# Stick-breaking units: scores copied out of PSUM at once, sums a step later, and one turning round for narrow units

## The chip, the core and the metric

The kernel runs on one core of a Trainium2 chip. The core has a matrix engine (TensorE, PE in the profile), VectorE (DVE), ScalarE (ACT), GpSimd (POOL), SyncE (SP) and 16 DMA engines. Each engine works through its own queue in order; they are tied to each other by semaphores. TensorE writes into PSUM, and VectorE and ScalarE read it there. The metric is the device time in microseconds (us), median of several runs; lower is better.

## What is computed

One inference step of a 2-layer decoder, for a prompt of 512 tokens and 8 samples of 8 tokens with 2048 cached keys each. Layer 0 runs two groups of attention heads side by side: mixer A (8 query heads, 2 key heads, a learned choice of keys, softmax) and mixer B, stick-breaking attention with 8 heads. Layer 1 is a differential attention, and both layers have a squared-ReLU MLP. The change concerns mixer B's prompt part, in fp32:

```python
def stick_breaking_attend(q, qpos, k, v, kpos):
    z = jnp.einsum('bthd,bshd->bhts', q, k) * dh ** -0.5
    strict = (kpos[None, :] < qpos[:, None])[None, None]
    log_stay = jnp.where(strict, jax.nn.log_sigmoid(-z), 0.0)
    shifted = jnp.concatenate([log_stay[..., 1:], jnp.zeros_like(log_stay[..., :1])], axis=-1)
    log_pass = lax.cumsum(shifted, axis=shifted.ndim - 1, reverse=True)
    weight = jnp.where(strict, jnp.exp(jax.nn.log_sigmoid(z) + log_pass), 0.0)
    o = jnp.einsum('bhts,bshd->bthd', weight, v)
```

In the kernel, with softplus(z) = max(z, 0) + log(1 + exp(-|z|)), the weight of a key is exp(z - sum of softplus(z) over this key and all later ones), so each row needs an absolute value, an exponential, a logarithm, a running sum from the right, a subtraction and another exponential.

## The kernel before

The prompt's attention of layer 0 is cut into 32 units: a unit is a pair of heads and a tile of 128 queries, with i + 1 key tiles of 128, where i runs 0, 1, 2, 3 and again (`unit_ab`). Units 0 to 15 are mixer A, units 16 to 31 mixer B. They go through a loop of 40 steps (`STEPS_AB`), written out in the same way on each engine; the step number is t = 8p + q. The same steps carry the samples' attention, in pairs of samples p: page keys in q = 0 to 4 (`keys_a`, `keys_b`), then the samples' softplus and softmax in q = 4 to 7, and in the next eight steps the turned weights (`turn_a`, `turn_b`) and the values (`values`, q = 4 to 7). Pages of 320 KB come by DMA into a ring of four slots, which TensorE frees. So steps 16 to 31 hold a mixer-B unit each, steps 16 to 20 and 24 to 28 page keys or new keys of the samples beside it, and steps 32 to 39 the last samples.

Of unit t, before the change:

- Step t, TensorE: `q_scores` (L646) writes both heads' scores into the two banks of `ps[0]` and adds the causal mask (L652). It waits (`read`) until VectorE is through with the scores of unit t - 1.
- Step t, ScalarE: `q_abs` (L1108) takes the absolute value out of PSUM, `q_log` (L1114, L1116) its exponential and logarithm.
- Step t, VectorE: `q_break`: softplus (L1538), one scan from the right for each head (L1542), and the difference (L1545), which reads `ps[0]` once more and writes into `sp_ab`. It stands behind the copy of the samples' keys (L1573, waits for this step's `keys_a`) and of their turned weights (L1601, waits for this step's `turn_b`).
- Step t + 1, ScalarE, first of all: `q_soft` (L1123), the exponential.
- Step t + 2, TensorE: `q_turn` transposes the weights tile by tile into `ps[1]` (L667), one round for each head, the first before the scores of the step and the second behind them. ScalarE copies each round out (`q_turn_out`, L1130), and the second round waits for the first one's copy. `q_sums` (L678) multiplies by the values at the step's end.
- Step t + 3, VectorE: `q_out` (L1550) takes the output.

Units of mixer A go the same way, with `q_max` (L1518, L1521) and `q_exp` (L1101) in place of the break, and L665 in place of L667.

On ScalarE a step is: exponential of unit t - 1, copy of the first round, absolute value, copy of the second round, turned weights of the samples (L1137), logarithm, keys of the samples (L1147), then in q = 4 the sample's absolute value and exponential (L1152, L1154), in q = 5 its logarithm (L1158) and the other mixer's exponential (L1162), in q = 7 the last exponential (L1167). On VectorE the sample's soft-plus (L1586) follows the break in q = 5, its scan comes in two halves around it in q = 6 (L1592), and the difference (L1596) opens q = 7.

## Time and profile before

| | us |
|---|---|
| Runs | 2201.99, 2200.22, 2200.10 |
| Median | 2200.22 |
| Profiled execution: time | 2190.5 |
| Profiled execution: span | 2188.8 |
| TensorE busy in the span | 1970.0 (90%) |
| VectorE busy | 736.9 (34%) |
| ScalarE busy | 422.4 (19%) |
| GpSimd busy | 267.6 (12%) |
| Mean DMA rate | 121 GB/s |

The profiled execution took 9.7 us less than the median of the timed runs. A row of the timeline gives the start in us from the span's start, the duration, the engine (PEld is TensorE's weight load), the line of the kernel, the operation and its operands with their shape, and in brackets how long the engine was idle before it and which instruction released it. The mixer-B units lie between 413 and 578 us of the span. The samples' last steps run to 629 us, where the output projection (L489) begins.

### The profile page before, as it was taken

What the parts mean: (1) busy time and instruction counts of PE and PEld (TensorE: products, weight loads), DVE (VectorE), ACT (ScalarE), POOL (GpSimd) and SP (SyncE); (2) the same over time, 40 slices, a digit from 0 to 9 for tenths busy, and PEclk for the clock granted to TensorE, in tenths of its full rate; (3) what the DMA queues carried; (4) which work ended last, traced back from release to release, by engine and by line L of the source; (5) the groups of instructions that cost most, each with busy time, mean ns of one, the idle gap of its engine ahead of it and who ended that gap; (6) DMA issues with size and microseconds to landing.
All of it is one profiled execution on the core that took longest, in us unless ns stands there. A gap on an engine that the chain in (4) does not pass through costs nothing.

```text
span 2188.8 us, 32301 instructions
## 1 busy us (share of the span) xinstructions
PE 1970.0 (90%) x11260; PEld 1426.0 (65%) x11260; DVE 736.9 (34%) x1603; ACT 422.4 (19%) x771; POOL 267.6 (12%) x482
## 2 busy tenths in 40 slices
PE   7899968877778999999999898688798999999996
PEld 5477524544566777777777674355576777777774
DVE  2489876555503311110000521577514111100002
ACT  1211024454403100000000300344513000000000
POOL 3002121221110000000000000233100000000000
PEclk9899977988789999999999999799999999999998
DMA  7111084876551222222222110899611222222221
GB/s 244 45 51 39 5 337 142 302 278 242 193 202 49 68 67 67 67 67 67 67 67 67 49 58 19 309 369 379 220 52 54 67 67 67 67 63 71 68 67 53
DMA packets 95092, 264.48 MB, mean 121 GB/s; under 512 B 13649, under 2 KB 20050, under 8 KB 94354
## 3 DMA queue, kind: packets, MB, share of 16 engines
q0 software_dynamic: 46560, 167.80, 22.6%
q1 hardware_dynamic: 44146, 88.86, 11.6%
q10 hardware_dynamic: 4288, 6.51, 0.9%
q8 instruction: 62, 1.02, 0.2%
q14 instruction: 36, 0.29, 0.0%
HBM read 255.30 MB, written 7.82 MB: 120 GB/s over the span
## 4 chain that ended last, share of the span: by engine, by line
PE 76%; DMA 6%; DVE 6%; issue 3%; ACT 3%; DVEq 3%; SPq 2%; ACTq 2%; POOLq 0%; POOL 0%; PEldq 0%
PE ps L489 60%; DMA arena<-in_kv_c 4%; PE ps L545 3%; DMA arena<-in_kv_ab 1%; SPq L348 1%; DVE arena L1310 1%; PE ps L729 1%; DVEq L1314 1%; ACTq L333 1%; PE ps L705 1%; PE ps L575 1%; DMA arena<-in_lambdas 1%; PE ps L665 1%; PE ps L715 1%; PE ps L646 1%
## 5 line engine op out<-in xcount | busy, mean ns | idle before, releaser
L489 PE MATMUL ps<-hs,wring 128*128 128x288 f32 x3520 | 869.9, 409 | 22.8 <-ACT hs L994 16.4
L489 PEld LDWEIGHTS ps<-hs,wring 128*128 128x128 f32 x3520 | 672.7, 192 | 216.2 <-issue 20.1
L489 PE MATMUL ps<-arena,wring 128*128 128x288 f32 x2048 | 500.5, 408 | 5.7 <-DVE arena L1344 5.7
L489 PEld LDWEIGHTS ps<-arena,wring 128*128 128x128 f32 x2048 | 391.0, 191 | 115.3 <-issue 6.6
L418 POOL DMA_DIRECT2D wring<-in_weights x170 | 90.1, 530 | 1346.5 <-PE ps L489 1345.2
L1342 DVE TENSOR_TENSOR arena<-arena,norm 128x576 f32 x64 | 48.5, 758 | 371.6 <-ACT arena L1013 365.2
L1299 DVE TENSOR_TENSOR norm<-norm 128x576 f32<-128x576 f32 x24 | 18.2, 759 | 448.6 <-ACT norm L1004 448.6
L1013 ACT ACTIVATE arena<-ps 128x576 f32 (+1 forms) x76 | 49.4, 650 | 527.3 <-PE ps L489 527.3
L1004 ACT ACTIVATE norm<-ps 128x576 f32<-128x576 f32 x32 | 20.8, 651 | 628.3 <-PE ps L489 628.3
L348 POOL DMA_DIRECT2D arena<-in_kv_ab x128 | 69.0, 539 | 312.7 <-PE ps L715 155.3
L1426 DVE TENSOR_SCALAR_CACHE_REDUCE arena<-arena,isel 128x1088 f32<-128x1088 f32 (+1 forms) x124 | 91.3, 793 | 4.9 <-issue 2.5
L348 POOL DMA_DIRECT2D arena<-in_kv_c x128 | 68.7, 536 | 169.5 <-PE ps L881 46.4
L545 PE MATMUL ps<-arena,hs 128*128 128x512 f32 (+1 forms) x160 | 72.7, 612 | 3.1 <-DVE arena L1327 2.4
L646 PE MATMUL ps<-arena 64*128 64x128 f32 (+3 forms) x128 | 30.3, 554 | 30.3 <-DVE wring L1545 28.6
L545 PEld LDWEIGHTS ps<-arena,hs 128*128 128x128 f32 (+1 forms) x160 | 29.1, 186 | 43.0 <-issue 38.8
L881 PE MATMUL ps<-arena 128*32 128x512 f32 (+1 forms) x320 | 36.0, 554 | 22.3 <-DMA arena<-in_kv_c 21.2
L1344 DVE TENSOR_TENSOR arena<-arena x64 | 48.5, 758 | 4.8
L758 PE MATMUL ps<-arena 128*32 128x128 f32 x1088 | 49.8, 303 | 0.0
L906 PE MATMUL ps<-arena 128*32 128x128 f32 x1088 | 33.8, 274 | 15.5 <-DMA arena<-in_kv_c 15.5
L755 PE MATMUL ps<-arena,norm 128*32 128x64 f32 x544 | 38.1, 240 | 9.9 <-DMA arena<-in_kv_ab 9.9
L665 PE MATMUL ps<-arena,wring 128*128 128x128 f32 x160 | 31.4, 336 | 17.2 <-ACT wring L1130 17.1
L1324 DVE TENSOR_TENSOR norm<-ps,cst 128x576 f32<-128x576 f32 x17 | 12.9, 758 | 97.6 <-PE ps L529 97.4
(237 smaller groups left out, 1747.1 us busy)
## 6 DMA issues: line engine op xcount, KB each, us to landing
wring<-in_weights POOLq DMA_DIRECT2D x174, 512.0 KB, 3.7
arena<-in_kv_ab SPq DMA_DIRECT2D x128, 320.0 KB, 5.2
arena<-in_kv_ab POOLq DMA_DIRECT2D x128, 320.0 KB, 6.4
arena<-in_kv_c SPq DMA_DIRECT2D x128, 256.0 KB, 4.9
arena<-in_kv_c POOLq DMA_DIRECT2D x128, 256.0 KB, 5.6
arena<-in_w_v_ab SPq DMA_DIRECT2D x1, 2592.0 KB, 24.2
xs<-in_x_t SPq DMA_DIRECT2D x4, 576.0 KB, 9.3
out_y_t<-xs SPq DMA_DIRECT2D x4, 576.0 KB, 2.8
```

Of the source, the lines that this page charges most:

```text
L348: eng.dma_start(kv_ring[:, slot, pp * width:(pp + 1) * width], source[v, ds(page, 1)].rearrange("o p x -> (o p) x")).then_inc(kv_landed[sl ...
L418: pool.dma_start(wring[:, slot], src.rearrange("p (k m) -> p k m", k=KD)).then_inc(w_landed[slot], 16)
L489: mm = pe.matmul(out[:, h * 512:h * 512 + TH], wring[:, slot, k], inp[:, b * KD + k, h * TH:(h + 1) * TH], start=(b == 0 and k == 0), stop ...
L545: mm = pe.matmul(out[0:m, 0:512], hs[:, k, t * P:t * P + m], w[:, k, 0:512], start=(k == 0), stop=(k == KD - 1))
L646: mm = pe.matmul(ps[0][:, s * 512:s * 512 + w], qk[rows, qc_, i * P:(i + 1) * P], qk[rows, kc_, 0:w], start=True, stop=(t < UNITS_A))
L665: mm = pe.matmul(ps[1][:, j * P:(j + 1) * P], tile, dg_a[u][:, s * P:(s + 1) * P], start=True, stop=True)
L755: pe.matmul(ps[3][r:r + 32, 512:576], pt_a[:, t * P + r:t * P + r + 32], row[:, 64 * o:64 * o + 64], start=False, stop=False)
L758: mm = pe.matmul(ps[3][32 * c:32 * c + 32, 576 + P * e:576 + P * (e + 1)], pt_b[:, t * P + 32 * c:t * P + 32 * c + 32], row[:, P * (c + 1) ...
L1013: act.activation(two(to), halves(ps[(o0 + j) % 2]), func, scale=scale).then_inc(dense_out, 1)
L1342: dve.tensor_tensor(u, u, rstd[:, 0:T], ALU.mult)
L1344: dve.tensor_tensor(u, u, u, ALU.mult).then_inc(relu_sq, 1)
L1426: dve.tensor_scalar(out[j], src[j], x, None, op, ALU.add, accum_out=cnt[:, j:j + 1])
```

## The change

- VectorE gets a new operation, `q_copy`, in step t: it copies the scores of unit t out of `ps[0]` into `sp_ab`, and this now releases the scores of unit t + 1 (`read`). ScalarE's `q_abs` waits for that copy and reads it.
- `q_break` of unit t moves to step t + 1, to the same place of VectorE's queue; it reads `sp_ab` and writes its result in place into the buffer of the logarithms. A new semaphore, `logs_done`, tells ScalarE of it.
- `q_soft` of unit t stays in step t + 1, but moves from the head of ScalarE's step to behind the samples' keys (L1147), ahead of the samples' softplus and exponentials.
- The turning stays in step t + 2, at the head of TensorE's step. For units with one or two key tiles (in both mixers) both heads are turned in one round, with one copy by ScalarE. For the others ScalarE's two copies stand together, ahead of `q_abs`.

```diff
--- before.py
+++ after.py
@@ -238,6 +238,7 @@
         tp_ab = wr0[:, 2048:4096].rearrange("p (r x) -> p r x", r=2)
         UNITS_A, UNITS_AB, STEPS_AB = 16, 32, 40
         ROT_A = 8
+        logs_done = sem("logs_done")
 
         sp_c = area(trc + 9216, 2048).rearrange("p (r x) -> p r x", r=2)
         dg_c = area(trc + 9216 + 2048, 256).rearrange("p (r x) -> p r x", r=2)
@@ -254,6 +255,14 @@
             if t < UNITS_A:
                 return AQ + c, AK, 0, c, i, t % 2, (i + 1) * P
             return BQ + c, BK + c, P + c * P, 4 + c, i, t % 2, (i + 1) * P
+
+        def heads_turned(t):
+
+            return [(0, 1)] if unit_ab(t)[4] <= 1 else [(0,), (1,)]
+
+        def rounds_to(t):
+
+            return sum(len(heads_turned(x)) for x in range(t))
 
         def uses_k0(p):
             return 4 * p - 2 if p else 0
@@ -652,25 +661,31 @@
                         pe.matmul(ps[0][:, s * 512 + i * P:s * 512 + w], C["ident"], C["strict"],
                                   start=False, stop=True).then_inc(ph["qk"], 1)
 
-            def q_turn(t, s):
+            def q_turn(t, r):
 
                 qc_, kc_, vc_, oc_, i, u, w = unit_ab(t)
-                if s == 0:
+                if r >= len(heads_turned(t)):
+                    return
+                if r == 0:
                     pe.wait_ge(ph["soft"], t + 1)
-                if 2 * t + s:
-                    pe.wait_ge(ph["turn_out"], 2 * t + s)
-                for j in range(i + 1):
-                    tile = sp_ab[:, u, s * 512 + j * P:s * 512 + (j + 1) * P]
-                    if t < UNITS_A:
-                        mm = pe.matmul(ps[1][:, j * P:(j + 1) * P], tile, dg_a[u][:, s * P:(s + 1) * P], start=True, stop=True)
-                    else:
-                        mm = pe.transpose(ps[1][:, j * P:(j + 1) * P], tile, C["ident"])
+                if t:
+                    pe.wait_ge(ph["turn_out"], rounds_to(t) + r)
+                elif r:
+                    pe.wait_ge(ph["turn_out"], r)
+                for n, s in enumerate(heads_turned(t)[r]):
+                    for j in range(i + 1):
+                        out = ps[1][:, n * w + j * P:n * w + (j + 1) * P]
+                        if t < UNITS_A:
+                            mm = pe.matmul(out, sp_ab[:, u, s * 512 + j * P:s * 512 + (j + 1) * P], dg_a[u][:, s * P:(s + 1) * P],
+                                           start=True, stop=True)
+                        else:
+                            mm = pe.transpose(out, qk[:, AQ + 2 * u + s, j * P:(j + 1) * P], C["ident"])
                 mm.then_inc(ph["turned"], 1)
 
             def q_sums(t):
 
                 qc_, kc_, vc_, oc_, i, u, w = unit_ab(t)
-                pe.wait_ge(ph["turn_out"], 2 * t + 2)
+                pe.wait_ge(ph["turn_out"], rounds_to(t + 1))
                 if t:
                     pe.wait_ge(ph["out"], t)
                 for j in range(i + 1):
@@ -1104,8 +1119,10 @@
             def q_abs(t):
 
                 *_, i, u, w = unit_ab(t)
-                act.wait_ge(ph["qk"], 2 * t + 2)
-                act.activation(qk[:, AQ + 2 * u:AQ + 2 * u + 2, 0:w], both(ps[0][:], w), ACT.Abs)
+                act.wait_ge(ph["read"], t + 1)
+                if t >= UNITS_A + 2:
+                    act.wait_ge(ph["turned"], rounds_to(t - 1))
+                act.activation(qk[:, AQ + 2 * u:AQ + 2 * u + 2, 0:w], both(sp_ab[:, u], w), ACT.Abs)
 
             def q_log(t):
                 *_, i, u, w = unit_ab(t)
@@ -1118,16 +1135,23 @@
             def q_soft(t):
 
                 *_, i, u, w = unit_ab(t)
-                act.wait_ge(ph["read"], t + 1)
-                z = both(sp_ab[:, u], w)
+                act.wait_ge(logs_done, t - UNITS_A + 1)
+                z = qk[:, AQ + 2 * u:AQ + 2 * u + 2, 0:w]
                 act.activation(z, z, ACT.Exp).then_inc(ph["soft"], 1)
 
-            def q_turn_out(t, s):
+            def q_turn_out(t, r):
                 *_, i, u, w = unit_ab(t)
-                act.wait_ge(ph["turned"], 2 * t + s + 1)
+                if r >= len(heads_turned(t)):
+                    return
+                act.wait_ge(ph["turned"], rounds_to(t) + r + 1)
                 if t >= 2:
                     act.wait_ge(ph["pv"], 2 * t - 2)
-                act.activation(tp_ab[:, u, s * 512:s * 512 + w], ps[1][:, 0:w], ACT.Copy).then_inc(ph["turn_out"], 1)
+                heads = heads_turned(t)[r]
+                if len(heads) == 2:
+                    act.activation(both(tp_ab[:, u], w), ps[1][:, 0:2 * w].rearrange("p (s x) -> p s x", s=2), ACT.Copy).then_inc(ph["turn_out"], 1)
+                else:
+                    at = heads[0] * 512
+                    act.activation(tp_ab[:, u, at:at + w], ps[1][:, 0:w], ACT.Copy).then_inc(ph["turn_out"], 1)
 
             def turn_a_out(p, g):
                 w = 512 if g < 4 else P
@@ -1168,14 +1192,11 @@
 
             for t in range(STEPS_AB):
                 p, q = t // 8, t % 8
-                if UNITS_A < t <= UNITS_AB:
-                    q_soft(t - 1)
                 if 2 <= t < UNITS_AB + 2:
                     q_turn_out(t - 2, 0)
+                    q_turn_out(t - 2, 1)
                 if UNITS_A <= t < UNITS_AB:
                     q_abs(t)
-                if 2 <= t < UNITS_AB + 2:
-                    q_turn_out(t - 2, 1)
                 if q < 5 and p:
                     turn_a_out(p - 1, q)
                 if UNITS_A <= t < UNITS_AB:
@@ -1184,6 +1205,8 @@
                     q_exp(t)
                 if q < 5 and p < 4:
                     keys_b_out(p, q)
+                if UNITS_A < t <= UNITS_AB:
+                    q_soft(t - 1)
                 if q == 4 and p < 4:
                     sample_abs(p)
                 if q == 5 and p < 4:
@@ -1513,7 +1536,7 @@
                 *_, i, u, w = unit_ab(t)
                 dve.wait_ge(ph["qk"], 2 * t + 2)
                 if t >= 2:
-                    dve.wait_ge(ph["turned"], 2 * t - 2)
+                    dve.wait_ge(ph["turned"], rounds_to(t - 1))
                 z = both(sp_ab[:, u], w)
                 dve.tensor_tensor(z, both(ps[0][:], w), pen_p[:, OFF[i]:OFF[i] + w].unsqueeze(1).broadcast_to([P, 2, w]),
                                   ALU.add).then_inc(ph["read"], 1)
@@ -1530,10 +1553,18 @@
                     op = dve.tensor_scalar(dg_a[u][:, s * P:(s + 1) * P], C["ident"], st_p[:, u, 4 + s:5 + s], None, ALU.mult)
                 op.then_inc(ph["soft"], 1)
 
+            def q_copy(t):
+
+                *_, i, u, w = unit_ab(t)
+                dve.wait_ge(ph["qk"], 2 * t + 2)
+                if t < UNITS_A + 2:
+                    dve.wait_ge(ph["turned"], rounds_to(t - 1))
+                dve.tensor_copy(both(sp_ab[:, u], w), both(ps[0][:], w)).then_inc(ph["read"], 1)
+
             def q_break(t):
 
                 *_, i, u, w = unit_ab(t)
-                e, z = qk[:, AQ + 2 * u:AQ + 2 * u + 2, 0:w], both(ps[0][:], w)
+                e, z = qk[:, AQ + 2 * u:AQ + 2 * u + 2, 0:w], both(sp_ab[:, u], w)
                 dve.wait_ge(ph["exp"], t + 1)
                 dve.scalar_tensor_tensor(e, z, 0.0, e, ALU.max, ALU.add)
                 dve.drain()
@@ -1541,8 +1572,8 @@
                     rev = qk[:, AQ + 2 * u + s, w - 1::-1]
                     dve.tensor_tensor_scan(rev, rev, rev, 0.0, ALU.add, ALU.bypass)
                 dve.drain()
-                dve.wait_ge(ph["turned"], 2 * t - 2)
-                dve.tensor_tensor(both(sp_ab[:, u], w), z, e, ALU.subtract).then_inc(ph["read"], 1)
+                dve.tensor_tensor(e, z, e, ALU.subtract).then_inc(logs_done, 1)
+                dve.drain()
 
             def q_out(t):
                 qc_, kc_, vc_, oc_, i, u, w = unit_ab(t)
@@ -1638,6 +1669,8 @@
                     chosen(t)
                 if t < UNITS_A:
                     q_max(t)
+                if UNITS_A <= t < UNITS_AB:
+                    q_copy(t)
                 if q == 0 and p >= 2:
                     weigh(p - 2)
                 if q == 1 and p >= 2:
@@ -1652,8 +1685,8 @@
                     weight(p - 1)
                 if q == 6 and p < 4:
                     scan(1056, KN)
-                if UNITS_A <= t < UNITS_AB:
-                    q_break(t)
+                if UNITS_A < t <= UNITS_AB:
+                    q_break(t - 1)
                 if q == 5 and p < 4:
                     soft_plus(p)
                 if q == 6 and p < 4:
```

## Rows read from the trace of the kernel before

**Rows 1.** Stretch table: length, busy us (count) per engine, PE clock, DMA share, GB/s

```profile
413.00:600.00 187.00, 143.04 (x1617) 89.52 (x1613) 101.68 (x178) 94.68 (x142) 34.34 (x64) 0.84 0.67 240
```

**Rows 2.** Waits, 413 to 600 us: total us, times, longest us

```profile
ACT wring L1123 <- DVE wring L1545: 33.7, 12, 4.2
...
PE ps L646 <- DVE wring L1545: 28.6, 12, 3.7
...
DVE arena L1538 <- ACT arena L1116: 10.6, 4, 4.1
```

**Rows 3.** Timeline, steps 19, 20: start us, us, engine, line [idle before <-releaser]

```profile
448.39 2.08 PE L646 MATMUL ps<-arena 64*128 64x512 f32 x4 [2.94 <-DVE wring L1545]
...
455.82 0.69 DVE L1573 COPY arena<-ps 128x512 f32<-128x512 f32 x1 [7.28 <-PE ps L705]
...
457.81 1.21 DVE L1538 SCALAR_TENSOR_TENSOR arena<-ps,arena 128x1024 f32<-128x1024 f32 x1
...
461.51 1.23 DVE L1545 TENSOR_TENSOR wring<-ps,arena 128x1024 f32<-128x1024 f32 x1
...
462.76 1.06 ACT L1123 ACTIVATE wring<-wring 128x1024 f32<-128x1024 f32 x1 [3.90 <-DVE wring L1545]
...
462.79 0.80 PE L646 MATMUL ps<-arena 64*128 64x128 f32 x4 [3.67 <-DVE wring L1545]
```

**Rows 4.** Timeline, steps 20 to 24

```profile
468.04 1.97 ACT L1152 ACTIVATE arena<-arena 128x2112 f32<-128x2112 f32 x1 [0.32 <-DVEq L1580]
...
472.29 0.70 PE L646 MATMUL ps<-arena 64*128 64x256 f32 x4
...
476.20 0.69 DVE L1538 SCALAR_TENSOR_TENSOR arena<-ps,arena 128x512 f32<-128x512 f32 x1 [4.06 <-ACT arena L1116]
...
476.48 1.09 PE L678 MATMUL ps<-wring,arena 128*64 128x128 f32 x16
...
478.92 2.35 DVE L1586 SCALAR_TENSOR_TENSOR arena<-arena 128x2112 f32<-128x2112 f32 x1
...
479.06 0.92 PE L646 MATMUL ps<-arena 64*128 64x384 f32 x4 [1.23 <-DVE wring L1545]
...
481.55 2.35 DVE L1592 TENSOR_TENSOR_SCAN arena<-arena 128x1056 f32<-128x1056 f32 x1
...
487.90 1.32 PE L646 MATMUL ps<-arena 64*128 64x512 f32 x4 [3.08 <-DVE wring L1545]
...
499.00 0.80 PE L646 MATMUL ps<-arena 64*128 64x128 f32 x4 [3.46 <-DVE wring L1545]
```

**Rows 5.** One line's instructions: count, shortest/median/longest ns, forms

```profile
L1538 DVE SCALAR_TENSOR_TENSOR arena<-ps,arena x16: 414/819/1225, 426.2 to 572.7; 128x256 f32<-128x256 f32 x4, 128x512 f32<-128x512 f32 x4, 128x768 f32<-128x768 f32 x4, 128x1024 f32<-128x1024 f32 x4
...
L1123 ACT ACTIVATE wring<-wring x16: 399/736/1057, 428.0 to 577.7; 128x256 f32<-128x256 f32 x4, 128x512 f32<-128x512 f32 x4, 128x768 f32<-128x768 f32 x4, 128x1024 f32<-128x1024 f32 x4
```

**Rows 6.** Timeline, start of step 17 on TensorE

```profile
428.11 0.70 PE L646 MATMUL ps<-arena 64*128 64x256 f32 x4
```

**Rows 7.** Timeline, steps 24 and 25

```profile
504.53 0.69 DVE L1573 COPY arena<-ps 128x512 f32<-128x512 f32 x1 [3.02 <-PE ps L705]
...
508.55 0.70 PE L646 MATMUL ps<-arena 64*128 64x256 f32 x4 [0.40 <-DVE wring L1545]
```

**Rows 8.** Timeline, steps 32 and 33, after the last unit's scores

```profile
582.90 0.69 DVE L1601 COPY arena<-ps 128x512 f32<-128x512 f32 x1 [4.39 <-PE ps L729]
...
584.28 1.12 PE L667 MATMUL ps<-cst,wring 128*128 128x128 f32 x4
```

**Rows 9.** Stretch table, the fifteen us around step 19

```profile
448.00:463.00 15.00, 10.93 (x57) 5.08 (x59) 7.41 (x10) 5.96 (x9) 2.15 (x4) 0.73 0.62 217
```

**Rows 10.** Timeline, scores of four tiles in step 27

```profile
528.37 1.13 PE L646 MATMUL ps<-arena 64*128 64x512 f32 x4 [2.93 <-DVE wring L1545]
```

**Rows 11.** Timeline, step 14 of the first half, TensorE and VectorE

```profile
400.39 0.79 PE L665 MATMUL ps<-arena,wring 128*128 128x128 f32 x2 [2.24 <-ACT wring L1130]
...
401.44 0.95 DVE L1518 TENSOR_TENSOR wring<-ps,arena 128x768 f32<-128x768 f32 x1
```

## The prediction

> **What bounds the kernel now.** The page's totals (in the table above) come first; they say nothing of one stage, and the change touches one, layer 0's attention. The table by stretch comes next. In the 187 us in which the stick-breaking units run, TensorE is busy 143.0 us, VectorE 101.7 and ScalarE 94.7 [rows 1]: none is full, so the stage is a loop of waits. The waits of that stretch name the loop [rows 2]: the score matmuls (L646) stand 28.6 us, 12 times, for the subtraction at L1545, and the weights' exponential (L1123) stands 33.7 us for the same one.
>
> The timeline of a step with page keys shows the loop's parts [rows 3]. Call S(t) the start of unit t's scores. S(19) is 448.39. TensorE works until VectorE can copy the sample keys at 455.82 (L1573); copy, maximum and the turned weights' copy take 1.99 us, to 457.81; then L1538, the scans and L1545 run until 462.74, and S(20) is 462.79. The exponential of unit 19 starts at the same moment, 462.76, for 1.06 us, and nobody waits for it: its unit is turned a whole step later. That is the row to keep in mind.
>
> I call "break" the four VectorE operations from L1538 to L1545. It lasts 4.93 us at four key tiles (457.81 to 462.74 [rows 3]). At two it lasts from 476.20 to just before S(22) = 479.06, 2.80 us [rows 4]; so 1.07 per tile, 1.73 at one, 3.86 at three. The exponential takes 0.40 to 1.06 us by width [rows 5].
>
> **The change, part by part.**
>
> *Scores copied out at once.* It adds 16 VectorE copies from PSUM. The nearest row, L1538 with the same PSUM source, takes 0.41 to 1.22 us by width, 0.82 in the middle [rows 5], so 13.1 us of VectorE work. In steps with page keys it lies in the gap in which VectorE waits for TensorE (7.4 us from S(19) to the keys' copy [rows 3]), so it costs nothing there; without that gap it would cost its 0.4 to 1.2 us, as in steps 21 to 23 below. What it releases is S(t+1), which then waits for no break.
>
> *Sums a step later.* Break(t-1) stands in step t where break(t) stood: behind the sample keys' copy and the turned weights' copy, which wait for TensorE's step t. Its exponential no longer has a step to itself: step t+1 of TensorE opens with the turning of unit t-1, which waits for it. So the old loop, break(t) to S(t+1), becomes break(t-1), exponential(t-1), turning, S(t+1). The wait moves one instruction forward in TensorE's queue, and everything behind (scores, sample keys, values) still stands behind it. This is the step on which the forecast rests: releasing the scores early gains nothing if the instruction ahead of them waits for later work.
>
> The ledger, step by step, with delta = new S minus old S:
>
> Step 16 has no break, but S(17) = 428.11 already followed TensorE's own queue, with no idle time before it [rows 6]. Delta 0. In steps 17 to 19, break and exponential are those of a unit one tile narrower: that gains 1.07 and costs 0.42 to 0.84 (exponential), 0.1 (two handovers) and 0.2 to 0.4 (turning ahead of the scores, offset where the second round is gone). Step 18: 2.79 + 0.63 + 0.1 + 0.44 against 3.86. Delta stays between 0 and -0.5; S(20) = 462.3.
>
> Step 20: break(19) with four tiles, in place of break(20) with one. ScalarE's queue now has exponential(19) ahead of the sample softplus (L1152, L1154), two of 1.97 us from 468.04 to 472.0, beside the small break [rows 4]. Break(19) runs 467.65 to 472.6, its exponential to 473.75, so S(21) = 474.25 against 472.29: delta +2.0. The softplus follows until 477.8.
>
> Step 21: the turned copy of unit 19 waits for that softplus, so TensorE's second round starts at 478.4; transposes, values and sums end at 482.3, 3.9 us on, as they did after 473.7 in the old step (sums from 476.48 for 1.09 [rows 4]). On ScalarE, with the durations of [rows 5]: the two turned copies to 479.6, absolute value, exponential and logarithm to 481.6, exponential(20) to 482.05. S(22) = 482.5 against 479.06: delta +3.5. The sample logarithm and exponential (L1158, L1162; as wide as L1152, so 3.9 us together) end at 486.0, VectorE's soft-plus (2.35 [rows 4]), which waits for the first of them, at 486.4.
>
> Step 22: output copy 0.3, copy of unit 22 0.96, half scan 2.35, break(21) 2.79, exponential 0.63 and the turning: 493.5, S(23) = 494.2 against 487.90. Delta +6.3. The scan that started at 481.55 [rows 4] now starts at 487.6; that is the cost, since everything behind it is VectorE work without a gap.
>
> Step 23: second half scan to 495.2, subtraction of logs 2.36 (as wide as the soft-plus), copy 1.22, break(22) 3.86, exponential 0.9: 503.9; S(24) = 504.3 against 499.00, delta +5.3. The 3.6 us of absolute value, exponential and logarithm that used to stand between scores and break are off the path here; that is a true gain of the change (VectorE waited 10.6 us for L1116 in 4 steps [rows 2]), and it is spent on copy and exponential.
>
> Step 24: keys' copy at 510.0 (S(24) + 5.5, as 499.00 to 504.53 [rows 4, 7]), two more copies to 512.1, break(23) 4.93 against break(24) 1.73, exponential and handovers 1.15, turning 0.4 to 0.6: S(25) = 518.8 against 508.55 [rows 7], delta +10.3. Eight steps cost 10.3 us.
>
> Steps 25 to 31 repeat this with the same parts: S(31) comes 16.6 late. In step 32 the second round of unit 30 follows 16.0 late; then break(31), which used to end at 577.7, stands behind the turned copy that was at 582.90 [rows 8]: 583.5 + 16.0, then 0.2 + 4.93 + 1.1 = 605.7, where unit 31 used to be turned at 584.28: +21.4. Everything after it (the last values, their page loads, the output projection) hangs on that queue.
>
> *Clock.* TensorE's granted clock is 0.84 in the stage [rows 1]. Before S(25) it would stand over 5 us where it stood 0.4 [rows 7]. After a stand of 2.94 us the four-tile scores of step 19 took 2.08 us [rows 3], in a stretch whose mean grant was 0.73 [rows 9], so partly at the lower level (1.2 GHz); at nearly full speed (2.4 GHz) the same scores took 1.13 [rows 10]. With what follows them one such stretch costs 1 to 2 us; I take 1.5 in all, with 0 and 6 as the ends.
>
> *One round for one or two tiles.* It removes 16 ScalarE copies and 16 handovers, and makes the rest wider. In the first half it touches 8 units; in two of their steps, 6 and 14, the second round waited for the first one's copy, behind the sample's work on ScalarE. In step 14 TensorE stood 2.24 us for it [rows 11]; I take as much for step 6. The round came at 400.39, but the mask addition that frees the score banks came at 401.44 [rows 11], because VectorE had a soft-plus first, and behind it scans: TensorE's gain is hidden. I cost it at nothing; if that cover were gone it would gain 4.5 us. In the second half its gain (0.1 to 0.4 us in steps 18 and 19) is in the ledger.
>
> *The operand side.* L1538 and L1545 read SBUF in place of PSUM. L1586 reads SBUF only: 2112 elements in 2.35 us [rows 4]; L1538 reads PSUM: 1024 in 1.21 [rows 3]. Both fit 1.05 ns per element plus about 0.14, so I take no gain. The Trainium skill's VectorE: DVE Perf Modes, section "Rules for kernel authors", says to copy PSUM to SBUF first if many operations follow; its section on the TRN2 errata gives VectorE a fixed 58 cycles from SBUF and 120 from PSUM. By that (an estimate from the page) 32 operations would gain 0.065 us each, 2.1 us in all. The rows here do not show that difference.
>
> Sum: 21.4 + 1.5 = +22.9. The profiled execution took 2190.5 us (span 2188.8), 9.7 less than the median of 2200.22; the difference is carried to the median: **2223 us**, profiled 2213.
>
> **The rivals.**
>
> *Faster (A).* The break starts before TensorE's next step wants it, the early release pays, and the waits at L646 in the steps without page keys vanish: 1.2 + 3.1 + 3.5 us per group of eight [rows 4], 15.6 for both, plus the 4.5 us of rounds: about 2180. It decides where VectorE has idle time ahead of the break in steps 21 to 23. For it: the 10.6 us [rows 2]. Against: two of these steps already hold a scan or soft-plus, and the exponential is in ScalarE's queue behind the sample's. The skill's rule to copy out first would point this way.
>
> *Nothing (B).* Copying early in the steps with page keys is neutral, as computed, and the steps 20 to 24 cost half of what I say because engines overlap where I lined them up, while the real gain is larger: within 4 us, 2196 to 2204.
>
> *Half (C).* The lining-up in step 24 or 32 is wrong (break(23) fits into TensorE's own work): 10 us less: 2208 to 2215.
>
> *Clock (D).* The longer stands bring the lower level in the eight steps with full page keys, by 1 to 2 us each (the scores alone 0.95 [rows 3, 10]), in place of my 1.5: 2230 to 2238. The waits before them grow by about 1 us only, against this.
>
> **How the numbers follow.** Forecast (2215 to 2230): 0.60. C: 0.15. D: 0.10. A: 0.09. B: 0.06. Range 2206 to 2234: it leaves out A and B, and the end of D. A measurement of this kernel can tell about 0.2% (4.4 us). Slower by more than that 0.85, within it 0.06, faster 0.09.
>
> **What the profile after would show.** The waits of L646 for VectorE gone, and in their place waits of L667 for L1123, of 30 us or more; L1123 waiting for the new subtraction in step 20 with L1152 behind it, starting near 474 and not 468; S(25) near 518; the scan of step 22 near 487. If L1123's waits are long but L667's are short, the forecast is wrong, as it is if L1152 still starts beside the break.

## The result, and the profile after

The changed kernel takes **2222.99 us** (median of 4 runs, 2219.09 to 2228.39) where the kernel before, beside it, takes 2201.10 (4 runs, 2200.10 to 2203.58): 1.0102 times as long, 95% interval 1.0080 to 1.0124, so about 22 us slower. The forecast was 2223 us. Its profiled execution is the slowest of the four, 2228.39 us (forecast 2213), span 2226.7, mean granted clock 0.942 (before 0.949). The page's totals of after:

```profile
PE 1979.5 (89%) x11260; PEld 1430.2 (64%) x11260; DVE 750.9 (34%) x1619; ACT 422.3 (19%) x755; POOL 267.6 (12%) x482
...
L682 PE MATMUL ps<-cst,arena 128*128 128x128 f32 x80 | 19.2, 372 | 52.3 <-ACT arena L1140 45.4
```

VectorE has 16 instructions and 14.0 us more (the copies), ScalarE 16 fewer (the second rounds of narrow units). The stretch table of after, columns as in [rows 1], answers to [rows 1]:

```profile
413.00:600.00 187.00, 134.55 (x1632) 83.84 (x1625) 110.31 (x186) 91.05 (x127) 36.47 (x68) 0.87 0.70 245
```

TensorE is busy 134.6 us of the same 187 us, not 143.0: it stands 8.5 us more. (Busy time is not work: the granted clock is 0.87 here and was 0.84.) In after the lines are L655 (scores), L682 (turning), L1562 (the new copy), L1569 to L1575 (the break), L1140 (exponential), L1154 (a turned head's copy), L1604 (keys' copy). The waits of after from 413 to 625 us (us in all, times, longest), which answer to [rows 2]:

```profile
PE ps L682 <- ACT arena L1140: 45.4, 14, 5.5
...
ACT arena L1140 <- DVE arena L1575: 36.6, 14, 7.1
DVE wring L1562 <- PE ps L661: 28.5, 10, 4.2
...
DVE arena L1604 <- PE ps L720: 17.7, 10, 3.7
...
PE ps L682 <- ACT wring L1154: 6.9, 4, 2.4
```

The 28.6 us for which the scores stood before are gone: no scores wait for VectorE in this stretch. In their place the turning stands 45.4 us, 14 times, for the exponential, which stands 36.6 us for the break. The timeline shows how, at the end of step 24 (columns as in [rows 3]); it answers to [rows 7]:

```profile
503.82 0.80 PE L655 MATMUL ps<-arena 64*128 64x128 f32 x4
...
512.77 1.23 DVE L1569 SCALAR_TENSOR_TENSOR arena<-wring,arena 128x1024 f32<-128x1024 f32 x1
...
516.49 1.23 DVE L1575 TENSOR_TENSOR arena<-wring,arena 128x1024 f32<-128x1024 f32 x1
517.75 1.06 ACT L1140 ACTIVATE arena<-arena 128x1024 f32<-128x1024 f32 x1 [4.16 <-DVE arena L1575]
...
518.86 1.11 PE L682 MATMUL ps<-cst,arena 128*128 128x128 f32 x4 [5.28 <-ACT arena L1140]
...
519.90 1.23 PE L655 MATMUL ps<-arena 64*128 64x256 f32 x4
```

The sums of unit 23, four tiles wide, come after the keys' copy of step 24, TensorE stands 5.28 us for their exponential, and the scores of step 25 stand behind that. In the kernel before they stood 0.40 us there, for a break of one tile.

**Where the time came from.** The start of a step's scores, counted from that of step 16 (412.65 us before, 416.68 after), and the start of the output projection counted in the same way, for every kernel that ran. Each is from one profile; the last column is the time over the kernel before, beside it:

| kernel | S(20) | S(25) | S(31) | projection | time / before, 95% |
|---|---|---|---|---|---|
| before | 50.1 | 95.9 | 153.9 | 216.8 | |
| after | 45.3 | 103.2 | 169.3 | 239.9 | 1.0102 (1.0080 to 1.0124) |
| e1 | 49.9 | 95.6 | 152.6 | 216.0 | 0.9981 (0.9961 to 1.0001) |
| e2 | 48.7 | 104.7 | 170.9 | 239.7 | 1.0081 (1.0053 to 1.0109) |
| e3 | 42.7 | 100.4 | 155.9 | 230.1 | 1.0028 (1.0007 to 1.0049) |
| e4 | 38.7 | 90.5 | 139.6 | 211.3 | 0.9955 (0.9935 to 0.9975) |
| e5 | 50.4 | 104.8 | 167.9 | 236.2 | 1.0062 (1.0041 to 1.0083) |
| e6 | 40.5 | 95.7 | 145.2 | 211.4 | 0.9964 (0.9944 to 0.9983) |
| e7 | 50.1 | 96.5 | 153.6 | 212.6 | 0.9967 (0.9950 to 0.9983) |
| e8 | 43.9 | 98.3 | 155.9 | 221.4 | 1.0003 (0.9987 to 1.0020) |
| e9 | 39.4 | 93.5 | 142.4 | 209.3 | 0.9951 (0.9932 to 0.9970) |
| e10 | 49.3 | 95.5 | 150.8 | 208.7 | 0.9954 (0.9933 to 0.9974) |
| e11 | 37.6 | 90.4 | 139.0 | 208.7 | 0.9929 (0.9903 to 0.9956) |
| e12 | 50.4 | 105.2 | 164.5 | 232.9 | 1.0044 (1.0026 to 1.0061) |

The stage is 23.1 us longer (239.9 - 216.8), close to the change in the median (21.9). e2 and e1 repeat the pair with 239.7 and 216.0. The two profiled executions differ by more, 37.9 us: 4.0 lie ahead of step 16 and 10.7 behind the projection's start. The 4.0 are not the change's doing: e8 and e4 have the code of after up to step 16 and start it at 412.38 and 412.95. Behind the projection's start the code is the same as before. Kernels that agree in time show such differences too: e1 has 1567.1 us behind that start, the profile of before 1559.4, and by this before's profile is a low one.

### The profile page after: what moved, and what is told of

Its sections match the earlier page's. It is cut to its first block, busy times and chain, and to the rows that moved or that the text cites. A ratio compares the mean times of both kernels' runs of the same rounds, so it can differ in the third digit from the quotient of the medians.

```text
span 2226.7 us, 32319 instructions
## 1 busy us (share of the span) xinstructions
PE 1979.5 (89%) x11260; PEld 1430.2 (64%) x11260; DVE 750.9 (34%) x1619; ACT 422.3 (19%) x755; POOL 267.6 (12%) x482
## 4 chain that ended last, share of the span: by engine, by line
PE 75%; DVE 7%; DMA 6%; ACT 3%; issue 3%; DVEq 2%; SPq 2%; ACTq 2%; POOL 0%; POOLq 0%; PEldq 0%
PE ps L498 59%; DMA arena<-in_kv_c 4%; PE ps L554 3%; DMA arena<-in_kv_ab 1%; SPq L357 1%; DVE arena L1333 1%; PE ps L896 1%; PE ps L744 1%; DVEq L1337 1%; DMA arena<-in_lambdas 1%; ACTq L342 1%; PE ps L584 1%; PE ps L720 1%; PE ps L679 1%; PE ps L730 1%
## 5 line engine op out<-in xcount | busy, mean ns | idle before, releaser
L896 PE MATMUL ps<-arena 128*32 128x512 f32 (+1 forms) x320 | 40.6, 622 | 29.6 <-DMA arena<-in_kv_c 27.6
L682 PE MATMUL ps<-cst,arena 128*128 128x128 f32 x80 | 19.2, 372 | 52.3 <-ACT arena L1140 45.4
L554 PEld LDWEIGHTS ps<-arena,hs 128*128 128x128 f32 (+1 forms) x160 | 28.9, 185 | 42.7 <-issue 38.5
L770 PE MATMUL ps<-arena,norm 128*32 128x64 f32 x544 | 39.0, 246 | 15.9 <-DMA arena<-in_kv_ab 15.9
L773 PE MATMUL ps<-arena 128*32 128x128 f32 x1088 | 51.6, 311 | 0.0
L682 PEld LDWEIGHTS ps<-cst,arena 128*128 128x128 f32 x80 | 12.1, 186 | 57.3 <-ACT arena L1140 48.9
L770 PEld LDWEIGHTS ps<-arena,norm 128*32 128x32 f32 x544 | 31.0, 125 | 21.1 <-issue 20.3
```

Source lines behind the costliest of these rows:

```text
L554: mm = pe.matmul(out[0:m, 0:512], hs[:, k, t * P:t * P + m], w[:, k, 0:512], start=(k == 0), stop=(k == KD - 1))
L682: mm = pe.transpose(out, qk[:, AQ + 2 * u + s, j * P:(j + 1) * P], C["ident"])
L770: pe.matmul(ps[3][r:r + 32, 512:576], pt_a[:, t * P + r:t * P + r + 32], row[:, 64 * o:64 * o + 64], start=False, stop=False)
L773: mm = pe.matmul(ps[3][32 * c:32 * c + 32, 576 + P * e:576 + P * (e + 1)], pt_b[:, t * P + 32 * c:t * P + 32 * c + 32], row[:, P * (c + 1) ...
L896: pe.matmul(ps[2][32 * c:32 * c + 32, lo:lo + w], qz_c[:, b % 2, 32 * c:32 * c + 32], kc[c], start=True, stop=True).then_inc(kv_free[g] if ...
```

## The experiments

Four theories. **T1**: the loop is the cause. With the sums a step late, keys' copy, break(t-1), exponential and turning lie one behind the other ahead of the scores. **T2**: the 16 added copies are. **T3**: the one round for narrow units is. **T4**: the exponential's place on ScalarE alone is.

### e1 and e2: the rounds alone, and all but the rounds (T3)

e1 is the kernel before with the new `heads_turned`, `rounds_to`, `q_turn` and `q_turn_out`; e2 is the changed kernel with

```diff
-            return [(0, 1)] if unit_ab(t)[4] <= 1 else [(0,), (1,)]
+            return [(0,), (1,)]
```

> The kernel before with the turning rounds of the change alone (one round for units of one or two key tiles); scores, sums and exponential stay in their old places. Theory 1 (the loss is the break and the exponential that now stand behind the samples' keys and ahead of the turning): within 4.5 us of before, more likely 0 to -4. Theory 2 (the loss is the 13 us of added VectorE copies): also near 0. Theory 3 (the joined rounds are what costs, since both heads' transposes now precede the scores): near +22.

> The changed kernel with two rounds for every unit, the rest as changed. Theory 1: +20 to +26 us against before. Theory 2: the same. Theory 3: near 0.

Measured: e1 0.9981 (0.9961 to 1.0001), e2 1.0081 (1.0053 to 1.0109). That is some 18 us slower than before, where 20 to 26 were expected, but the interval reaches 24. e2's stage is as long as after's, with the same wait at its head (35.4 us, 13 times, from 413 to 600). So T3 falls: the rounds cost nothing, and at most they gain a few us.

### e3: scores copied at once, sums and exponential where they were

The changed kernel with two rounds, the break of unit t in step t and the exponential at the head of ScalarE's step. ScalarE's two turned copies still stand together, as in after:

```diff
+                if UNITS_A < t <= UNITS_AB:
+                    q_soft(t - 1)
                 if 2 <= t < UNITS_AB + 2:
                     q_turn_out(t - 2, 0)
...
-                if UNITS_A < t <= UNITS_AB:
-                    q_break(t - 1)
+                if UNITS_A <= t < UNITS_AB:
+                    q_break(t)
```

> The changed kernel with two rounds, with the break of unit t back in step t and its exponential back at the head of ScalarE's step t + 1: only the copy of the scores out of PSUM is left of the change. All of the copies' VectorE work is in it, none of the delay of the sums. Theory 1: -5 to -15 us, since the scores (1.3 to 3.2 us with their masks) come off the loop in most of 16 steps, while the exponential still stands ahead of the turned copies on ScalarE. Theory 2: +5 to +13 us.

Measured: 1.0028 (1.0007 to 1.0049), 6 us slower than before and not 5 to 15 faster: a miss for T1, and within what T2 said (+5 to +13). Up to S(20) the early release gave 7.4 us (50.1 against 42.7), and at the projection this profile was 13.3 us behind. The waits of e3 from 413 to 600 us, and then the start of its second turning round in step 24:

```profile
PE ps L682 <- ACT wring L1154: 44.6, 13, 9.0
ACT arena L1140 <- DVE arena L1575: 33.1, 12, 3.9
```

```profile
502.40 1.06 ACT L1140 ACTIVATE arena<-arena 128x1024 f32<-128x1024 f32 x1 [3.15 <-DVE arena L1575]
...
503.36 0.47 ACT L1154 ACTIVATE wring<-ps 128x384 f32<-128x384 f32 x1
...
503.88 0.90 PE L682 MATMUL ps<-cst,arena 128*128 128x128 f32 x3 [7.86 <-ACT wring L1154]
```

Nobody wants that exponential before the next step, but it stands ahead of the turned copy (L1154) in ScalarE's queue, and TensorE's second round wants the copy. TensorE was let go by the scores and stood 7.86 us at the next instruction that leads back to the same break. Releasing one instruction of a loop moves the wait to the next one: T1's mechanism, in a kernel that has no late sums.

### e6, e7, e9, e10: the exponential out of the way

e6 is e3 with the exponential behind the two turned copies. e7 is the kernel before with only the exponential moved, to the changed kernel's place behind the samples' keys (T4 alone):

```diff
-                if UNITS_A < t <= UNITS_AB:
-                    q_soft(t - 1)
                 if 2 <= t < UNITS_AB + 2:
                     q_turn_out(t - 2, 0)
...
                     keys_b_out(p, q)
+                if UNITS_A < t <= UNITS_AB:
+                    q_soft(t - 1)
```

> The kernel of e3_copy_same_step with the exponential of unit t - 1 behind the two turned copies of unit t - 2 on ScalarE, not ahead of them. TensorE's second round then waits neither for the scores' release nor for the exponential. Theory 1: -5 to -20 us against before. Theory 2: as e3, +5 to +10.

> The kernel before with one edit: the exponential moved to the change's place on ScalarE, behind the samples' keys. The break is in its old step, so its result is there since the step before. Theory 1 (late exponential costs only because the break is late too): 0 to -8 us. Theory 4 (the place of the exponential alone makes the loss): +12 to +22.

Measured: e6 0.9964 (0.9944 to 0.9983), e7 0.9967 (0.9950 to 0.9983). T4 falls: alone, the exponential's new place gains some 7 us. It does so behind S(31) only (153.6 against 153.9 there, 212.6 against 216.8 at the projection). And e6, one edit from e3, is 0.9964 where e3 is 1.0028, and TensorE waits 11.9 us for L1154 from 413 to 625 us where it waited 44.6 in e3: the stand at L1154 was what ate the early release. T2 had put e6 at 5 to 10 us slower than before; it holds all 16 copies and is 8 us faster. e9 is e6 with the one round, e10 is e7 with it:

> This is the kernel of e6 (copy at once, sums in their own step, exponential of unit t - 1 behind the two turned copies) with the changed kernel's one round for units of one or two key tiles. Run e6 was at 0.9964 of before, and the rounds alone (e1) at 0.9981. If the two gains lie in different waits they add up: 0.993 to 0.996, 6 to 15 us faster than before, the waits of TensorE for L1154 short. If the rounds' gain is noise, this comes out as e6 did, 0.995 to 0.998. Slower than before would speak against both.

> The kernel before with one round for units of one or two key tiles, and with the exponential of unit t - 1 behind the samples' keys on ScalarE; no copy, the sums in their own step and reading PSUM. It is e1 and e7 together, and it differs from e9 in the copy with the early release (and in where the exponential stands behind the turned copies). If the copy's work and its early release cancel out, as e6 beside e7 says (0.9964 and 0.9967), e10 and e9 agree within 0.3%. If the early release pays once the exponential is out of the way, e9 is faster by more than 0.3%. I expect 0.993 to 0.997 of before for e10, and no difference from e9 that can be told.

Measured: e9 0.9951, e10 0.9954, alike. So copying the scores out with an early release is worth what it costs here, about nothing, even with the loop kept open. The two also differ in the exponential's place (in e9 right behind the turned copies, in e10 behind the samples' keys) and in the order of ScalarE's copies, so this is a balance and not the copy alone. e9's interval (0.9932 to 0.9970) can't tell whether the gains of e6 and of the rounds add up.

### e5 and e12: the copies' price (T2)

e5 is e3 with the early release taken back; e12 is e5 with ScalarE's turned copies around the absolute value again, as before. So e12 differs from the kernel before by the copy and its handover, with the break reading SBUF and writing in place. The line that takes the release back, and then what e12 changes in e5:

```diff
                     pe.wait_ge(ph["read"], t)
+                if t > UNITS_A:
+                    pe.wait_ge(logs_done, t - UNITS_A)
```

```diff
                     q_turn_out(t - 2, 0)
-                    q_turn_out(t - 2, 1)
                 if UNITS_A <= t < UNITS_AB:
                     q_abs(t)
+                if 2 <= t < UNITS_AB + 2:
+                    q_turn_out(t - 2, 1)
```

> The kernel of e3_copy_same_step (copies, break and exponential in their old steps, two rounds), but the scores of unit t + 1 wait for the break of unit t again, as before the change. It holds the copies' work without what they release. Theory 1 (a step is a loop; early release only moves the wait to the next instruction that needs the break): +3 to +10 us, and within 5 us of e3. Theory 2 (the copies' 13 us are the loss): +10 to +15. If the early release is worth something by itself, this is slower than e3 by more than 5 us.

> The kernel of e5 (copy in step t, its early release taken back, two rounds, sums and exponential where they were before), but with ScalarE's two turned copies standing as in the kernel before: the first, then the absolute value, then the second. So it differs from the kernel before by the VectorE copy and its handover alone. Run e5 was 1.0062 of before with its profile's S(31) 14.0 us late. If the 14 us are the copy's (chain scores, copy, absolute value, exponential, logarithm, sums, next scores, in every step without a gap ahead of the samples' keys), this is at 1.003 to 1.008, S(31) 8 to 14 us late. If they are mostly the second turned copy standing ahead of the absolute value, it is at 0.999 to 1.003, S(31) at most 6 us late. I expect the first, at the lower end, for the copy and handover are 0.5 to 1.3 us in some 8 of 15 steps.

Measured: e5 1.0062 (1.0041 to 1.0083), some 14 us, which is T2's figure (+10 to +15) and not T1's (+3 to +10), and 7 us slower than e3; e12 1.0044 (1.0026 to 1.0061), some 10 us, S(31) 10.7 us late. In the profiles e5 is 3.4 us later there than e12, which may be the turned copies' order; the two times can't tell them apart. So the copies have a price when nothing is released early, and where it falls it is more than their 1.2 us. They are not what makes the changed kernel slow: e4, e6, e9 and e11 hold all of them and are faster than before, and e8 holds them and is level. T2 falls as the cause of the 22 us, though the copies do have a price. VectorE of e12, end of step 22 and start of step 23, and after it ScalarE's absolute value:

```profile
492.96 2.42 DVE L1626 TENSOR_TENSOR_SCAN arena<-arena 128x1056 f32<-128x1056 f32 x1
495.45 2.36 DVE L1630 TENSOR_TENSOR arena<-arena 128x2112 f32<-128x2112 f32 x1
...
497.93 1.22 DVE L1565 COPY wring<-ps 128x1024 f32<-128x1024 f32 x1
```

```profile
499.17 1.06 ACT L1127 ACTIVATE arena<-wring 128x1024 f32<-128x1024 f32 x1 [5.16 <-DVE wring L1565]
```

The same instruction in the kernel before:

```profile
490.40 1.02 ACT L1108 ACTIVATE arena<-ps 128x1024 f32<-128x1024 f32 x1 [1.41 <-PE ps L652]
```

The scores of that step started at 493.01 in e12 and at 487.90 before. The copy takes 1.22 us but stands behind the samples' scan and subtraction in VectorE's queue. The absolute value used to wait for the mask alone and started 2.5 us after the scores; now it waits for the copy and starts 6.2 us after them. S(24) comes 14.9 us after S(23), before 11.1 ([rows 4]: 487.90 and 499.00).

### e8, e4, e11: late sums, but at the front of VectorE's step

If T1 is right, the sums of unit t - 1 need not wait for the keys of step t: their logarithm is long there. e8 is the changed kernel with only this:

```diff
+                if UNITS_A < t <= UNITS_AB:
+                    q_break(t - 1)
                 if UNITS_A <= t < UNITS_AB:
                     q_copy(t)
...
                     scan(1056, KN)
-                if UNITS_A < t <= UNITS_AB:
-                    q_break(t - 1)
```

e4, and e11, the same kernel on another chip, also put `q_soft(t - 1)` ahead of `q_abs(t)` on ScalarE, and ahead of both the copy of the samples' turned weights (`turn_a_out`).

> The changed kernel with one edit: the break of unit t - 1 at the front of VectorE's step t. The exponential stays behind the samples' keys on ScalarE. Theory 1: most of the loss goes, -12 to +5 us against before, a few us above e4. Theory 4: it stays near +15 to +22, since the exponential has not moved.

> The changed kernel with the same operations, but the break of unit t - 1 moved to the front of VectorE's step t (ahead of the copy of unit t and of the samples' keys), and its exponential on ScalarE moved from behind the samples' keys to just ahead of the absolute value. Theory 1: the break then runs while TensorE does the step's keys, and nothing waits for keys, break and exponential in a row: -10 to -30 us against before. Theory 2: the same work is done, so it stays at +15 to +25.

> The kernel of e4 once more (copy at once, sums of unit t - 1 at the front of VectorE's step t, exponential of unit t - 1 ahead of the absolute value), beside e9 and e10 on one chip. It was at 0.9955 of before [0.9935, 0.9975]. I expect 0.993 to 0.998 again, 4 to 15 us faster than before, and the start of the output projection 3 to 8 us earlier than before's, counted from the start of step 16. Within 0.2% of before would say that the gain of e4 was that chip's noise.

Measured: e8 1.0003 (0.9987 to 1.0020), so one move of the break takes back what the change costs, but for what the interval leaves (its profile's projection is 4.6 us late): T1 stands. Its TensorE waits 27.2 us for the exponential (L1140) from 413 to 625 us, not 45.4. e4 0.9955 (0.9935 to 0.9975) and e11 0.9929 (0.9903 to 0.9956, expected 0.993 to 0.998): late sums are 10 to 16 us faster than before, if they come first and their exponential, too, comes ahead of the absolute value. TensorE's waits in e11, 413 to 625 us:

```profile
PE ps L682 <- ACT wring L1154: 17.2, 7, 5.1
PE ps L770 <- DMA arena<-in_kv_ab: 10.6, 2, 6.3
PE ps L682 <- ACT arena L1140: 10.1, 4, 3.9
```

Both e4 and e11 are over 14 us ahead at S(31) and only 5 to 8 at the projection; e4's 10 us are the least of what I expected of it (10 to 30 us). e11 loses some of it in step 32 (timeline of e11):

```profile
563.63 0.90 PE L682 MATMUL ps<-cst,arena 128*128 128x128 f32 x3 [3.91 <-ACT arena L1140]
...
567.27 1.95 ACT L1191 ACTIVATE arena<-arena 128x2112 f32<-128x2112 f32 x1
569.12 0.47 ACT L1154 ACTIVATE wring<-ps 128x384 f32<-128x384 f32 x1
569.64 0.90 PE L682 MATMUL ps<-cst,arena 128*128 128x128 f32 x3 [5.11 <-ACT wring L1154]
```

The second of these waits for a turned copy (L1154) that stands behind the samples' last exponential (L1191) in ScalarE's queue. e4, e9, e10 and e11 beat both kernels: they are 0.5 to 0.7% faster than the one before. Their intervals overlap, so which is best can't be told. Moving L1191 as well was not tried.

## Why the prediction was right, step by step

**The mechanism.** "The wait moves one instruction forward in TensorE's queue" is what the waits show (45.4 us at L682, forecast 30 or more), and e8 shows it is the cause: with the break ahead of the keys' copy, nothing is lost.

**The ledger**, as differences after - before of the table's kind, in us:

| | S(20) | S(21) | S(22) | S(23) | S(24) | S(25) | S(31) | turning of unit 31 |
|---|---|---|---|---|---|---|---|---|
| forecast | -0.5 | +2.0 | +3.5 | +6.3 | +5.3 | +10.3 | +16.6 | +21.4 |
| measured | -4.8 | -2.4 | +0.6 | +1.8 | +0.8 | +7.3 | +15.4 | +19.8 |

Two entries of the forecast are loose: the terms of step 23 add up to 503.5, not 503.9, and the 16.0 us of step 32 stand without their terms. Both are 0.6 us or less.

*Steps 17 to 19 were mis-sized*: S(20) is at -4.8 where 0 to -0.5 stood. I summed VectorE's and ScalarE's times and left out that TensorE would run at another clock. After's step 19:

```profile
450.46 1.13 PE L655 MATMUL ps<-arena 64*128 64x512 f32 x4
...
454.73 0.69 DVE L1604 COPY arena<-ps 128x512 f32<-128x512 f32 x1 [1.25 <-PE ps L720]
...
459.62 0.96 DVE L1575 TENSOR_TENSOR arena<-wring,arena 128x768 f32<-128x768 f32 x1
...
462.01 0.80 PE L655 MATMUL ps<-arena 64*128 64x128 f32 x4
```

The four-tile scores take 1.13 us, not 2.08 as in [rows 3], and the keys' copy follows 4.27 us after them, not 7.43. That is 3.2 of the 4.8 us. Some 0.4 of these is the second turning round, which stood behind the scores before and is now joined to the first; the rest is TensorE's own work at a higher clock. This gain is no sure part of the change: e2, which differs from after by the rounds alone, has its scores of that step at the longer time and S(20) at 48.7, only 1.4 ahead of before, and still reaches the projection where after does (239.7 and 239.9):

```profile
447.73 0.63 PE L682 MATMUL ps<-cst,arena 128*128 128x128 f32 x2 [2.82 <-ACT arena L1140]
448.30 2.08 PE L655 MATMUL ps<-arena 64*128 64x512 f32 x4
```

*Steps 20 and 21* went in the order that was forecast, step 20 at its size (+2.4, forecast +2.5), step 21 at twice its size (+3.0, forecast +1.5). The sample's softplus (L1176) stands behind the exponential of unit 19, and the turned copy (L1154) behind the softplus:

```profile
472.20 1.06 ACT L1140 ACTIVATE arena<-arena 128x1024 f32<-128x1024 f32 x1 [5.41 <-DVE arena L1575]
...
473.17 1.95 ACT L1176 ACTIVATE arena<-arena 128x2112 f32<-128x2112 f32 x1
473.31 0.66 PE L682 MATMUL ps<-cst,arena 128*128 128x128 f32 x4 [2.95 <-ACT arena L1140]
...
477.68 0.66 PE L682 MATMUL ps<-cst,arena 128*128 128x128 f32 x4 [2.44 <-ACT wring L1154]
```

The times named ahead (L1152, now L1176, near 474; S(25) near 518; the scan of step 22 near 487) came at 473.17, 519.90 and 486.77. That they are so near is partly luck: step 16 began 4.0 us later in this profile, and the gain of steps 17 to 19 offsets it.

*Steps 22 and 23* gave +1.2 and -1.0, forecast +2.8 and -1.0. *Step 24* gave +6.5, forecast +5.0, with the stand of "over 5 us" at 5.28. *Steps 25 to 31* gave +8.1, forecast +6.3, and the last break +4.3, forecast +4.8:

```profile
601.15 0.69 DVE L1632 COPY arena<-ps 128x512 f32<-128x512 f32 x1 [5.84 <-PE ps L744]
...
601.98 1.23 DVE L1569 SCALAR_TENSOR_TENSOR arena<-wring,arena 128x1024 f32<-128x1024 f32 x1
...
606.95 1.06 ACT L1140 ACTIVATE arena<-arena 128x1024 f32<-128x1024 f32 x1 [7.08 <-DVE arena L1575]
...
608.06 1.11 PE L682 MATMUL ps<-cst,arena 128*128 128x128 f32 x4 [5.47 <-ACT arena L1140]
```

This is the row that was at 584.28 before [rows 8]: the break of unit 31 behind the samples' turned copy. From it to the projection another 3.3 us came, for which the forecast had 1.5 of clock. Most of it isn't clock: TensorE's value matmuls (L755, now L770) wait 12.5 us for page loads there, before 9.9 (2.6 us more), and its busy time is 0.8 us longer (29.4 us at a grant of 0.64, before 28.6 at 0.70). The page loads were named as hanging on that queue and put at nothing:

```profile
PE ps L755 <- DMA arena<-in_kv_ab: 9.9, 2, 6.0
```

```profile
PE ps L770 <- DMA arena<-in_kv_ab: 12.5, 2, 7.4
```

(Before from 584.3 to 630 us, after from 608 to 657.) So the sum of 22.9 was met (23.1 in the stage, 21.9 in the medians) because two misses met, which is luck: a gain of 4.3 us in steps 17 to 19 that I did not see, and steps behind them that cost 2.7 (to the last turning) and 1.8 us (from there on) more than I had put down.

**Copies at nothing.** The sizes were right (L1562 takes 0.42 to 1.23 us in after), but the cost of a copy is not its duration: e12 puts the 16 copies at some 10 us, by the place in VectorE's queue. In the changed kernel the absolute value has a step to spare: from 413 to 625 us no VectorE instruction waits for the logarithm, where L1538 waited 10.6 us before and the same operation 14.5 in e12. So that price did not come in there. That the early release covers the copies elsewhere is shown by e9 beside e10; what the copies cost inside the changed kernel no run tells apart. "Nothing" fits the runs, and the reason given, the gap ahead of the keys' copy, was at most half of it.

**The rounds at nothing.** e1 is 3 us faster, its interval reaching zero. Right within what can be told.

**The operand side.** L1569 reads SBUF now, and takes as long as L1538 did from PSUM, 414/819/1225 ns [rows 5]. Shortest, median and longest in after:

```profile
L1569 DVE SCALAR_TENSOR_TENSOR arena<-wring,arena x16: 415/820/1226, 437.7 to 602.0; 128x256 f32<-128x256 f32 x4, 128x512 f32<-128x512 f32 x4, 128x768 f32<-128x768 f32 x4, 128x1024 f32<-128x1024 f32 x4
```

L1575 takes 424/826/1226 ns, L1545 took 425/825/1226. The 0.065 us an operation, the estimate from the two figures of the Trainium skill's VectorE: DVE Perf Modes (TRN2 errata), are not in these rows.

**The rivals.** A (faster) would have needed the break to start before TensorE wants it; e4 and e11 build just that, and are 10 to 16 us faster, not 20. B, C and D didn't come: D's lower clock shows in part, in the stretch around S(25), while the clock was higher before S(20).

## What to carry to other kernels

When a buffer is freed earlier, look at the next instruction in the waiting engine's queue and follow it back: if it leads to the same late work, nothing is gained (e3), and if the change has put that work later, everything behind it is late too. Software-pipelined work whose inputs are a step old belongs at the front of its engine's step, ahead of whatever waits for the current one: this alone was 1% here (e8 against after), and some 0.5% more with the exponential early too (e4 against e8). Whether late sums are then better than sums in their own step these runs can't tell (e4 and e11 beside e9 and e10). And a short operation on the path can cost more than its duration, by its place in the queue (e12).

## What was not expected of the hardware

TensorE's clock did not follow the length of its waits. The stretch tables from 428 to 463 us, of before, of after and of e4 (columns as in [rows 1]):

```profile
428.00:463.00 35.00, 27.06 (x181) 13.04 (x181) 18.01 (x28) 15.06 (x25) 7.79 (x15) 0.88 0.74 256
```

```profile
428.00:463.00 35.00, 27.31 (x210) 13.70 (x203) 18.43 (x33) 16.00 (x24) 8.58 (x16) 0.98 0.78 264
```

```profile
428.00:463.00 35.00, 32.44 (x340) 17.88 (x338) 25.57 (x45) 20.94 (x32) 9.90 (x19) 1.00 0.92 323
```

The granted clock was 0.88, 0.98 and 1.00. In before TensorE stood 2.94 us ahead of the four-tile scores of step 19, in after 2.71 ahead of the turning that these scores follow. The scores took 2.08 us before, partly at the lower level (1.2 GHz), and 1.13 in after, at the full one or near it (2.4 GHz). e2 stood 2.82 us at the same place as after, and its scores took 2.08. So stands of nearly the same length went either way, and what decides is not shown by these runs. Of the 4.8 us that after was ahead at S(20), some 2.7 are TensorE's own work running faster, which the durations of that step before did not show. Around S(25) it went the other way: from 505 to 560 us the grant was 0.91 before and 0.83 in after (the same us, not the same steps: S(25) is at 508.55 before and at 519.90 in after).

```profile
505.00:560.00 55.00, 45.07 (x500) 26.21 (x495) 28.98 (x52) 31.11 (x47) 12.88 (x24) 0.91 0.72 253
```

```profile
505.00:560.00 55.00, 41.83 (x303) 21.94 (x304) 27.91 (x50) 21.45 (x37) 8.58 (x16) 0.83 0.60 209
```
